# Preparing a gated recurrence in eight steps of 512 tokens instead of four of 1024

## What was changed

Each head is prepared in two halves of 512 tokens (four chunks). There are eight preparations instead of four, every one with the same operations on 128 x 512 tiles. The slices are nine steps, dealt to the four units of the half before as (0, 1), (2, 3), (4, 5, 6), (7, 8). The raw inputs come in rings of four half tiles, the prepared tiles in rings of two halves. The state goes on from the first half of a head to the second. The scores of the first unit of each half wait for the last step of its preparation, and are issued behind the output of the unit before; within a half, they are issued ahead of it as before. The preparation alone at the start covers 512 tokens.

```diff
@@ -2578,19 +2578,22 @@
...
-    HALF = NC // 2
+    HC = NC // 2
+    NG_, NX = 2 * H, 4
+    STEPS = (0, 1), (2, 3), (4, 5, 6), (7, 8)
...
-        x, q, vt = two("f_raw", [P, T]), two("q", [P, T]), two("iT", [P, NC, P])
-        le, nlk, b, nb, ke, reset = (sb(n, [P, T]) for n in ("log1p", "neg_logk", "b", "logk_b", "ke", "reset"))
-        lev, k, eb, qb, keT = two("levels", [P, NL, T]), two("k", [P, T]), two("e_cum", [P, T]), two("qb", [P, T]), two("keT", [P, NC, P])
+        x, q, vt = ([sb(f"{n}{i}", shape) for i in range(NX)] for n, shape in (("f_raw", [P, BANK]), ("q", [P, BANK]), ("iT", [P, HC, P])))
+        le, nlk, b, nb, ke, reset = (sb(n, [P, BANK]) for n in ("log1p", "neg_logk", "b", "logk_b", "ke", "reset"))
+        lev, k, eb, qb, keT = two("levels", [P, NL, BANK]), two("k", [P, BANK]), two("e_cum", [P, BANK]), two("qb", [P, BANK]), two("keT", [P, HC, P])
...
-        po = [K.ps(f"hg_o{u}", [P, HALF, P], st) for u in U]
-        pt, psu = K.ps("hg_turn", [P, HALF, P], st), K.ps("hg_su", [P, P], st)
...
-                for h in range(H):
-                    w, rows = h % 2, slice(h * P, (h + 1) * P)
-                    if h >= 2:
-                        sp.wait_ge(s_b, h - 1)
-                    sp.dma_start(x[w][:], fF[rows, :]).then_inc(s_x[w], 16)
-                    if h >= 2:
-                        sp.wait_ge(s_o, NC * (h - 1))
-                    sp.dma_start(q[w][:], qF[rows, :]).then_inc(s_qv[w], 16)
-                    sp.dma_start(vt[w][:], vT[:, rows].rearrange("(c t) v -> t c v", t=P)).then_inc(s_qv[w], 16)
+                for g in range(NG_):
+                    i, rows, t = g % NX, slice(g // 2 * P, (g // 2 + 1) * P), slice(g % 2 * BANK, (g % 2 + 1) * BANK)
+                    if g >= NX:
+                        sp.wait_ge(s_b, g - NX + 1)
+                    sp.dma_start(x[i][:], fF[rows, t]).then_inc(s_x[i], 16)
+                    if g >= NX:
+                        sp.wait_ge(s_o, HC * (g - NX + 1))
+                    sp.dma_start(q[i][:], qF[rows, t]).then_inc(s_qv[i], 16)
+                    sp.dma_start(vt[i][:], vT[t, rows].rearrange("(c t) v -> t c v", t=P)).then_inc(s_qv[i], 16)
...
+                def prelude(g, s):
                     if s == 1:
-                        act.wait_ge(s_nlk, h + 1)
-                        if h >= 2:
-                            act.wait_ge(s_lv, NC * (h - 1))
-                        act.activation(k[h % 2][:], nlk[:], ACT.Exp, scale=-1.0).then_inc(s_k, 1)
-                        act.wait_ge(s_b, h + 1)
-                        if h >= 2:
-                            act.wait_ge(s_S, nS(NC * (h - 1)))
-                        act.activation(eb[h % 2][:], b[:], ACT.Exp).then_inc(s_eb, 1)
-                        level(h, 0)
-                        level(h, 1)
-                    elif 2 <= s < NL:
-                        level(h, s)
-                        if s == 2:
-                            act.wait_ge(s_kd, h + 1)
+                        act.wait_ge(s_nlk, g + 1)
+                        if g >= 2:
+                            act.wait_ge(s_lv, HC * (g - 1))
+                        act.activation(k[g % 2][:], nlk[:], ACT.Exp, scale=-1.0).then_inc(s_k, 1)
+                        act.wait_ge(s_b, g + 1)
+                        if g >= 2:
+                            act.wait_ge(s_S, nS(HC * (g - 1)))
+                            act.wait_ge(s_qb, g - 1)
+                        act.activation(eb[g % 2][:], b[:], ACT.Exp).then_inc(s_eb, 1)
+                    elif s == 2:
+                        level(g, 0)
+                        level(g, 1)
+                    elif 3 <= s <= NL:
+                        level(g, s - 1)
+                        if s == 3:
+                            act.wait_ge(s_kd, g + 1)
                             act.activation(ke[:], ke[:], ACT.Exp).then_inc(s_ke, 1)
...
+                        if s == 7:
+                            keys_turned(g)
...
                 log1p(0)
-                for s in range(NC):
+                for s in range(NL + 2):
                     prelude(0, s)
                 log1p(1)
-                for h in range(H):
-                    for c in range(NC):
-                        if c == 0 and h:
-                            copied(h - 1, 1)
-                        if c == HALF:
-                            copied(h, 0)
-                        if h + 1 < H:
-                            prelude(h + 1, c)
-                        if c == 6 and h + 2 < H:
-                            log1p(h + 2)
-                copied(H - 1, 1)
+                for g in range(NG_):
+                    for c in range(HC):
+                        if c == 0 and g:
+                            copied(g - 1)
+                        if g + 1 < NG_:
+                            for s in STEPS[c]:
+                                prelude(g + 1, s)
+                        if c == 2 and g + 2 < NG_:
+                            log1p(g + 2)
+                copied(NG_ - 1)
...
-                def prelude(h, s):
-                    w = h % 2
+                    d = span(lev[g % 2][:, n, :], L)
+                    dve.wait_ge(s_e, NL * g + n + 1)
+                    dve.tensor_tensor(d[:, :, 1, :], d[:, :, 1, :], span(q[g % NX][:], L)[:, :, 1, :], ALU.mult).then_inc(s_qm, 1)
+
+                def prelude(g, s):
+                    i = g % NX
                     if s == 0:
...
                     elif s == 1:
-                        dve.wait_ge(s_b, h + 1)
+                        dve.wait_ge(s_b, g + 1)
                         dve.scalar_tensor_tensor(nb[:], nlk[:], -1.0, b[:], ALU.mult, ALU.subtract).then_inc(s_nb, 1)
-                        if h >= 2:
-                            dve.wait_ge(s_lv, NC * (h - 1))
-                        dve.wait_ge(s_nb, h + 1)
-                        diffs(h, 0)
-                        diffs(h, 1)
                     elif s == 2:
-                        diffs(h, 2)
-                        if h:
-                            dve.wait_ge(s_kt, 2 * h)
-                        last = chunks(b[:])[:, :, P - 1:P].to_broadcast([P, NC, P])
-                        dve.tensor_tensor(chunks(ke[:]), last, chunks(nb[:]), ALU.add).then_inc(s_kd, 1)
-                    elif s < NL:
-                        diffs(h, s)
+                        if g >= 2:
+                            dve.wait_ge(s_lv, HC * (g - 1))
+                        dve.wait_ge(s_nb, g + 1)
+                        diffs(g, 0)
+                        diffs(g, 1)
+                    elif s <= NL:
+                        diffs(g, s - 1)
                         if s == 3:
-                            dve.wait_ge(s_qv[w], 32 * (h // 2 + 1))
-                            scaled(h, 0)
-                        scaled(h, s - 2)
-                        if s == 5:
-                            dve.wait_ge(s_eb, h + 1)
-                            if h >= 2:
-                                dve.wait_ge(s_o, NC * (h - 1))
-                            dve.tensor_tensor(qb[w][:], q[w][:], eb[w][:], ALU.mult).then_inc(s_qb, 1)
+                            if g:
+                                dve.wait_ge(s_kt, g)
+                            last = chunks(b[:])[:, :, P - 1:P].to_broadcast([P, HC, P])
+                            dve.tensor_tensor(chunks(ke[:]), last, chunks(nb[:]), ALU.add).then_inc(s_kd, 1)
+                        if s == 4:
+                            dve.wait_ge(s_qv[i], 32 * (g // NX + 1))
+                            scaled(g, 0)
+                        if s >= 4:
+                            scaled(g, s - 3)
+                        if s == 6:
+                            dve.wait_ge(s_eb, g + 1)
+                            if g >= 2:
+                                dve.wait_ge(s_o, HC * (g - 1))
+                            dve.tensor_tensor(qb[g % 2][:], q[i][:], eb[g % 2][:], ALU.mult).then_inc(s_qb, 1)
                     else:
-                        scaled(h, s - 2)
-                        scaled(h, s - 1)
+                        scaled(g, s - 3)
+                        scaled(g, s - 2)
...
-                for s in range(NC):
+                for s in range(NL + 2):
                     prelude(0, s)
                 for u in range(NU):
-                    h, c = u // NC, u % NC
+                    g, c, first = u // HC, u % HC, u % NC == 0
...
                     dve.tensor_tensor(att[u % 2][:], pa[u % 2][:], masks, ALU.mult).then_inc(s_m, 1)
-                    if c < NC - 1:
+                    if u % NC < NC - 1:
...
-                        if c == 0:
+                        if first:
...
                             dve.tensor_copy(S[0][:], psu[:]).then_inc(s_S, 1)
                         else:
                             dve.wait_ge(s_S, nS(u))
-                            dve.scalar_tensor_tensor(S[c % 2][:], S[(c - 1) % 2][:], eb[h % 2][:, c * P + P - 1:c * P + P], psu[:],
```

(241 more changed lines are left out.)

## What the kernel has to compute

```python
def hgrn2_mix(q_raw, f_raw, i_raw, g_raw, lower_bound, gnorm_g):
    '''HGRN2: S_t = diag(f_t) S_{t-1} + (1 - f_t) i_t^T, o_t = S_t^T q_t, chunkwise. (B,S,512) each.'''
    ...
    f = lower_bound + (1.0 - lower_bound) * jax.nn.sigmoid(f_raw.astype(f32))
    k = 1.0 - f
    log_f = jnp.log(f)
    ...
    def step(state, inp):
        qc, kc, vc, lfc = inp
        b = jnp.cumsum(lfc, axis=2)
        b_last = b[:, :, -1:, :]
        o_inter = jnp.einsum('bhck,bhkv->bhcv', qc * jnp.exp(b), state)
        rel = jnp.where(causal[:, :, None], b[:, :, :, None, :] - b[:, :, None, :, :], -jnp.inf)
        scores = jnp.einsum('bhik,bhjk,bhijk->bhij', qc, kc, jnp.exp(rel))
        o_intra = jnp.einsum('bhij,bhjv->bhiv', scores, vc)
        state = (jnp.exp(b_last[:, :, 0, :])[..., None] * state
                 + jnp.einsum('bhck,bhcv->bhkv', kc * jnp.exp(b_last - b), vc))
        return state, o_inter + o_intra
```

## Where the time went without the edit

| | |
|---|---|
| time, median of 3 | 3310.9 us (3310.02 to 3321.2) |
| the profiled execution: its time | 3313.77 us |
| its span on the profile | 3311.6 us |
| granted TensorE clock, mean | 0.943 |
| busy: TensorE / VectorE / ScalarE | 90% / 53% / 38% |
| stage of the change | from about 1855 to 2024 us of the span |

### One profiled run, no edit

One profiled execution on the slowest core, in us unless ns is written; L12 is line 12 of the kernel. 1 busy time (PEld: TensorE's weight loads), 2 busy tenths in 40 slices (PEclk: granted clock), 3 DMA queues, 4 the chain that ended last, 5 costly groups with the idle time before them and its releaser, 6 DMA issues. The chain is left out here.

```text
span 3311.6 us, 46832 instructions
## 1 busy us (share of the span) xinstructions
PE 2968.4 (90%) x17182; PEld 2111.5 (64%) x17183; DVE 1746.2 (53%) x2670; ACT 1262.9 (38%) x2003; POOL 301.5 (9%) x447
## 2 busy tenths in 40 slices
PE   7999889789699999987999598668889999999988
PEld 5788667666333333326788596357657888887776
DVE  6221664563543042328644685765558777744554
ACT  5220223350444455445433343411325545533423
POOL 2000002320022232220000000000000000000000
PEclk9999989789799999998999798789999999999999
DMA  6332564733599699883433211100322222263532
GB/s 216 106 100 66 164 195 162 208 104 123 227 385 409 244 393 408 317 317 117 121 112 95 70 49 55 67 2 18 100 76 77 77 90 82 96 216 131 169 108 83
DMA packets 342844, 509.82 MB, mean 154 GB/s; under 512 B 46589, under 2 KB 239940, under 8 KB 339472
## 3 DMA queue, kind: packets, MB, share of 16 engines
q1 hardware_dynamic: 308576, 436.81, 38.2%
q0 software_dynamic: 16336, 44.15, 3.5%
q10 hardware_dynamic: 17760, 26.48, 2.3%
HBM read 431.42 MB, written 85.10 MB: 156 GB/s over the span
## 5 line engine op out<-in xcount | busy, mean ns | idle before, releaser
L2293 PE MATMUL exp_up_psum<-exp_w,exp_x 128*64 128x512 f32 x1536 | 343.6, 600 | 5.5 <-issue 4.9
L2293 PEld LDWEIGHTS exp_up_psum<-exp_w,exp_x 128*64 128x64 f32 x1536 | 107.1, 138 | 208.5 <-issue 207.4
L2216 DVE COPY exp_w<-hN 128x1024 f32<-128x1024 f32 x128 | 89.5, 699 | 260.6 <-PE exp_up_psum L2293 239.4
L2350 ACT ACTIVATE exp_w<-exp_w_raw_down 128x1024 f32 x188 | 185.3, 1056 | 36.4 <-DMA exp_w_raw_down<-in_expert_w_out 36.2
L2310 PE MATMUL exp_down_psum<-exp_w,exp_h_turned 128*64 128x512 f32 x768 | 177.5, 600 | 6.5 <-ACT exp_w L2350 6.3
L2216 DVE COPY exp_w<-exp_w_raw_up 128x1024 f32<-128x1024 f32 x128 | 90.4, 710 | 119.3 <-PE exp_up_psum L2293 109.2
L427 PE MATMUL in_ps_psum<-hN_hi,in_wh 128*128 128x512 f32 x336 | 134.5, 400 | 4.7 <-DVE hN_lo L815 4.7
L428 PE MATMUL in_ps_psum<-hN_lo,in_wh 128*128 128x512 f32 x336 | 132.5, 394 | 0.0
L429 PE MATMUL in_ps_psum<-hN_hi,in_wl 128*128 128x512 f32 x336 | 132.4, 394 | 0.0
L4102 DVE TENSOR_TENSOR up_wl<-up_w,up_wh 128x512 fp32r<-128x512 f32 x133 | 91.7, 690 | 73.0 <-ACT up_wh L3972 72.8
L4147 DVE TENSOR_TENSOR up_lo_B<-up_w,up_hi_B 128x512 fp32r<-128x512 f32 (+1 forms) x66 | 57.4, 870 | 123.1 <-ACT up_hi_B L4019 123.0
(11 more groups left out here) (852 smaller groups left out, 7556.9 us busy)
## 6 DMA issues: line engine op xcount, KB each, us to landing
exp_w_raw_up<-in_expert_w_in SPq DMA_DIRECT2D x128, 512.0 KB, 15.9
exp_w_raw_down<-in_expert_w_out SPq DMA_DIRECT2D x128, 512.0 KB, 15.3
hN<-in_expert_w_in SPq DMA_DIRECT2D x128, 512.0 KB, 15.1
in_w<-in_w_in SPq DMA_DIRECT2D x50, 512.0 KB, 4.2
up_w<-in_ffn_up SPq DMA_DIRECT2D x88, 256.0 KB, 3.3
up_w<-in_ffn_down SPq DMA_DIRECT2D x22, 512.0 KB, 3.4
up_down_a<-ffn_act SPq DMA_DIRECT2D x44, 256.0 KB, 3.3
up_w<-in_ffn_down SPq DMA_DIRECT2D x44, 256.0 KB, 2.8
```

The lines of the kernel that those rows point to most:

```text
L2216: dve.tensor_copy(w[:, c, :], raw[u][c]).then_inc(s_have[c], 1)
L2293: mm = pe.matmul(pu[lanes(j), :, :], xt[:, c % (KT // 2), lanes(c // (KT // 2))], f[:, :, j * FH:(j + 1) * FH], start=c == 0, stop=c == KT ...
L2350: act.activation(w[:, KT + k, :], K.exp_down[:, bass.ds(r + k, 1), :].rearrange("p o n -> p (o n)"), ACT.Copy).then_inc(s_down[k], 1)
```

## Timing with the edit

The edit hardly moved the run time (+0.26%).

The kernel with the change takes 3320.35 us (median of ten, 3314.53 to 3328.36), the kernel before 3310.74 us (median of ten). The ratio is 1.0026, 95% interval 1.0018 to 1.0034: slower by about 8.6 us, 6 to 11. The profiled execution took 3319.94 us with a span of 3317.9 us and a mean granted clock of 0.944.

A forecast was written before the change was run, and what follows sets the result against it. VectorE was taken to set the pace of the overlapped stretch; a gain of about 11 us in the first preparation against a cost of about 12 us gave +1 us: 3312 us, 3303 to 3321 in 8 cases of 10.

The forecast's parts named there:

- VectorE sets the pace of the units that have a preparation beside them: Overlapped stretch: VectorE's only real gap is 2.95 us at the head's boundary; a head takes 35.6 us.
- The forecast reckoned with 0.07: Fixed cost per VectorE instruction, some 0.07 us; 27 more instructions per head make 1.8 us.
- Gain of about 11 us in the first preparation: First preparation, nothing overlapping: VectorE's chain 9 us less, three ScalarE steps an estimated 1.4, smaller load under 1.
- A half of about 19.3 us, cost about 12 us: Overlapped stretch: masks and state updates 5.6, preparation 11.4, boundary 2.3; in all 151 us after against 139 before.
- the last half at 16 us and the last head before at 32: End of the stage: seven halves and a last of 16 us, against three heads of 35.6 and one of 32.
- The time ends at 3312 us: Whole kernel: gain and cost sum to +1 us, no measurable change; within 0.5% given 0.91.
- the strongest way to a slower end: Doubled boundaries: clock at 0.50, 4 us more at each of seven, giving 3340 us; slower by over 0.5% given 0.06.

The follow-up runs named there:

- the second set of runs: The changed kernel run once more with no edit, on the chip of the follow-up experiments: 3322.59 us (median of 4), ratio 1.0040 to the kernel before.

## Review

### Why the prediction was right at the full clock and missed the loss

The forecast was 3312 us, 3303 to 3321, no change that can be measured; the time was 3320.35 us against 3310.74 before, inside the range but 0.7 us from its upper end, and a small loss that can be measured.

The main cause of the measured outcome, 1.0026 of the time before (about 8.6 us more), is TensorE's clock. In the fourth unit of each half TensorE waits 2.4 to 2.6 us for VectorE, and behind some of these waits its granted clock falls to the lower of its two levels (a mean of 0.55 over the next 3.7 us), so the half takes 20.9 to 21.0 us in place of 19.4. Four of seven halves were such in one profile, together 6.3 us, and three in another, 4.6 us. With eight products put into that idle time on TensorE, whose results are overwritten, and nothing else changed, all seven took 19.4 us in the one profile taken, and the kernel took 3313.43 us, ratio 1.0001 (0.9992 to 1.0010), where the changed kernel without them took 3322.59 us in the same set of runs. All else that the change does cancels to about 1 us. The ledger of the stage, from its first load to its last store, by the profiles:

| us | first preparation | units | stage |
|---|---|---|---|
| before | 32.1 | 137.9 | 170.0 |
| after | 20.2 | 156.9 | 177.1 |
| after, TensorE's idle time filled | 20.5 | 150.5 | 171.0 |
| before, VectorE's instructions cut in two | 33.9 | 142.7 | 176.6 |
| after, no wait at the boundaries of halves | 20.1 | 134.7 | 154.8 |

- **VectorE sets the pace of the units that have a preparation beside them: right.** With the waits at the boundaries taken away (the first scores of each half computed from older tiles) a half took 16.9 us, of which VectorE was busy 16.75. In the kernel before, cutting its 27 instructions of a preparation in two made a head 1.6 us longer, 37.3 in place of 35.7, so 0.06 us for each instruction more. The forecast reckoned with 0.07; the rows it read, 1.13 us for 1024 columns and 0.61 for 512, give 0.09.
- **Gain of about 11 us in the first preparation: right, a little small.** It went from 32.1 to 20.2 us, 12.0 less: 9.2 of VectorE's chain (21.0 to 11.8), 1.3 of three ScalarE steps (1.06 to 0.63 us each), 1.4 of the load (3.9 to 2.5 us from its issue to the first ScalarE step).
- **A half of about 19.3 us, cost about 12 us: right at the full clock.** 19.37 us was measured. Six halves in place of three heads cost 116.2 - 107.0 = 9.2 us, and the last head, formerly all without a preparation beside it, now has one beside its first half, 3.4 more: 12.6 us. A half is 1.5 us longer than half a head; 0.8 of that are the fixed costs, by the run with the instructions cut in two, and the other 0.7 is about what the second boundary adds: VectorE waits 2.16 or 2.36 us at the end of every half, against 2.95 once a head. The forecast had the two nearly even as well, 0.9 and about 1. It put the last half at 16 us and the last head before at 32; they took 15.0 and 30.9, and the two errors cancel.
- **The time ends at 3312 us: this step failed.** The lower clock at the new boundaries was named as the strongest way to a slower end, but as a rare case, all or nothing, at 4 us for each of seven boundaries. It came in both profiles of the changed kernel, at 7 of the 14 boundaries, and at 1.4 to 1.6 us each: the clock is back before the unit ends, and part of the slow stretch is hidden. With three or four of them, 5 to 6 us, the same sum gives 3317 to 3318 us. That the time stayed in the range is in part luck: the range wasn't drawn for such losses. What was missing was the place: the idle time that leads to the low clock isn't VectorE's wait at the boundary, which the forecast looked at, but TensorE's own wait one unit earlier. Two things meet there. The steps of the preparation are dealt so that VectorE's stretch before the fourth mask is long (5.3 us from mask to mask, against TensorE's 4.0 a unit), and TensorE has no next scores to compute in it, as they wait for the preparation. With the same stretch but those scores issued ahead, TensorE waited only 0.6 us, and the clock stayed at 1.00. Before, stretches of up to 6.0 us stood where scores were issued ahead, and the one before a head's last mask was 3.2 us; the longest such wait was 1.5 us, and the clock stayed at 1.00 from 1890 us to the end of the stage.

The Trainium skill, "TensorE: Matmul & The Clock Gate", in its section "What's actually happening", says that the array's clock is gated between two levels, by how busy it has been lately; by that rule, this trace agrees: among the units, the low stretches stand only behind the waits of 2.4 to 2.6 us, and went away when products filled them.

The Trainium skill, "VectorE: DVE Perf Modes", in its section on the errata of SBUF operands, says that each instruction has a fixed latency, so that many small tiles pay it many times, and gives (N + 151)/0.96 ns for an fp32 tensor_tensor. For N of 256, 512 and 1024 this is 424, 691 and 1224 ns; this trace has 420, 684 and 1220 as durations. What a cut costs in a row of instructions is less, as they overlap in the trace (those of 256 columns last 0.42 us and start every 0.33 to 0.34): 0.06 to 0.07 us, where 151/0.96 ns from that formula would be an estimate of 0.16.

One point stays open. The stage accounts for 7.1 us in the first profile and for 5.6 in the second, and the ratio in the second set of runs, 1.0040 (1.0025 to 1.0056), stands for 8 to 19 us. Its profiled execution was the shortest of the four there. More low stretches in the others would explain it, seven of them being worth about 11 us; so would a longer time outside the stage, which was some 10 us shorter in one of the six profiles than in the five others. No run here tells the two apart.

### What to carry to other kernels

Halving the tiles of the pipelined preparation shortened only the one that runs alone; where the engine that prepares also sets the pace of the overlapped part, the work so removed comes back beside the units, with the fixed costs of twice as many instructions and twice as many hand-over points on top. Compare that engine's work in total and its waits, not the length of the start. Look at the longest idle time of TensorE that the new hand-over points bring, since a wait of some 2.5 us cost up to 1.6 us of clock behind it; eight products without use in that wait were worth 6 us of the stage here. Another deal of the steps, with a short one before the unit that has no scores to issue ahead, as the kernel before had it, might do the same without extra work; it wasn't run.

### What the runs showed of the hardware that was not expected

TensorE's granted clock fell behind idle times of 2.39 to 2.62 us in 7 of 13 cases (in the second profile, the first of the seven waits was only 1.62 us), in places that changed from one execution to the next, and behind none of up to 1.7 us within the units of the six profiles. The same 16 records took 2.05 us at the full clock and 3.34 to 3.68 us where it fell, and the half as a whole 1.4 to 1.6 us more. The idle time before them was the same in both, so its length alone doesn't say whether the clock will fall.
